# Cross-attention's scores and weighted values in three split products, and FFN's norm in one VectorE step, in a hybrid decoder layer

## The diff under test

Cross-attention's queries, keys, probabilities and values are each kept as a high part, which ACT writes, and a rest, which VectorE writes; scores and weighted values call `mm3` in place of `mm`. Queries, probabilities and values are split from PSUM; keys are split from `kx` in SBUF. The orders of ACT and VectorE between the query projection and the output projection are rewritten around the new steps. Before FFN, VectorE multiplies by root and gain in one step, after the root; the diagonal is gone and the turn is a transpose by the identity. Left out below: the names of semaphores and buffers.

```diff
...
@@ -217,8 +219,9 @@
         own(ctx, "gap_x", D)
         px_ = own(ctx, "px", XH * 2 * NMEM)
         px = px_.rearrange("p (h t m) -> p h t m", t=2, m=NMEM)
-        qx_ = own(ctx, "qx", KD * T)
-        qx, gain_pre = v3(qx_, T), qx_[:, 0:D]
+        with ExitStack() as stage:
+            qx_high = v3(stage.enter_context(nc.sbuf_tensor("qx_high", [P, KD * T], F32R))[:, :], T)
+        gain_pre = own(ctx, "gain_pre", KD * T)[:, 0:D]
         own(ctx, "gap0", A_AT - 7 * D - 2 * D)
         w_late = [pair(ctx, f"w{i}", HALF, 256) for i in range(2)]
         with ExitStack() as stage:
@@ -227,9 +230,14 @@
             w_wo += [pair(stage, "wo2", HALF, 256), w_kx]
         with ExitStack() as stage:
             y_high = v3(stage.enter_context(nc.sbuf_tensor("y_high", [P, 8 * T], F32R))[:, :], T)
-            ptx = own(stage, "ptx", XH * 2 * T).rearrange("p (h m t) -> p h m t", m=2, t=T)
+            qx_rest = v3(stage.enter_context(nc.sbuf_tensor("qx_rest", [P, KD * T], F32R))[:, :], T)
             y_rest = v3(stage.enter_context(nc.sbuf_tensor("y_rest", [P, 8 * T], F32R))[:, :], T)
-            y_split = [y_high, y_rest]
+            y_split = kx_split = ptx_split = [y_high, y_rest]
+        qx_split = [qx_high, qx_rest]
+
+        def vx_split(m, cs):
+            return [vx_high[:, m, cs], flat(w_wo[0][m])[:, cs]]
+
         act_high = v3(ctx.enter_context(nc.sbuf_tensor("act_high", [P, NFF * T], F32R))[:, :], T)
         own(ctx, "gap1", 3 * 8 * T - NFF * T)
         w_late += [pair(ctx, f"w{i}", HALF, 256) for i in range(2, HALF_BUFS)]
...
@@ -954,9 +961,11 @@
 
                 o = v3(pe_open(pe, f"xs{h}", h)[:, :], NMEM)
                 moved(pe, f"q{h}")
+                pe.wait_ge(S["kx_rest"], h + 1)
                 for m in range(2):
                     for k in range(2):
-                        last = mm(o[:, m, :], qx[:, 2 * h + k, m * P:(m + 1) * P], kx[:, 2 * h + k, :], k == 0, k == 1)
+                        last = mm3(o[:, m, :], [x[:, 2 * h + k, m * P:(m + 1) * P] for x in qx_split],
+                                   [x[:, 2 * h + k, :] for x in kx_split], k == 0, k == 1)
                 last.then_inc(full[h], 1)
 
             for i in range(N_WQ):
@@ -983,7 +992,8 @@
                 for d in range(2):
                     for m in range(2):
                         c0 = h * XD + d * P
-                        last = mm(o[:, d, :], vx[:, m, c0:c0 + P], ptx[:, h, m, :], m == 0, m == 1)
+                        last = mm3(o[:, d, :], vx_split(m, slice(c0, c0 + P)),
+                                   [x[:, 2 * h + m, :] for x in ptx_split], m == 0, m == 1)
                 last.then_inc(full[h], 1)
             def ox_arrives(kt):
                 if kt % 2 == 0:
@@ -995,10 +1005,9 @@
                     i = 2 * m + half
                     o = v3(pe_open(pe, f"fft{i}", i)[:, :], P)
                     pe.wait_ge(S["xn_ready"], i + 1)
-                    pe.wait_ge(S["diag_ready"], m + 1)
                     for k in range(4):
                         c = 4 * half + k
-                        last = mm(o[:, k, :], xtmp[:, m, c * P:(c + 1) * P], diag[:, m, :])
+                        last = nc.tensor.transpose(o[:, k, :], xtmp[:, m, c * P:(c + 1) * P], const("ident"))
                     last.then_inc(full[i], 1)
 
             split_token_major(2 * S_WO, "wo", (4, 5, 6, 7), ox_split, range(KD), 6, ox_arrives,
@@ -1271,8 +1280,8 @@
                 o = wait_full(act, f"wkv{i}")
                 c0 = 512 * ((i - 4) // 2)
                 act.wait_ge(S["mem_col"], 2)
-                a.activation(vx[:, i % 2, c0:c0 + 512], o[:, :], ACT.Copy,
-                             scale=mem_col[:, i % 2:i % 2 + 1]).then_inc(free_of(f"wkv{i}"), 1)
+                a.activation(vx_high[:, i % 2, c0:c0 + 512], o[:, :], ACT.Copy,
+                             scale=mem_col[:, i % 2:i % 2 + 1]).then_inc(S["vx_high"], 1)
 
             split = [0]
 
@@ -1587,27 +1596,47 @@
                                      scale=rst_pre[:, m:m + 1], accum_out=xsum[:, 2 * h + m:2 * h + m + 1])
                 e.then_inc(free_of(f"xs{h}"), 1)
 
-            for i in range(N_WQ):
-                highs(H_WQ + 6 + 2 * i)
-                project(f"q{i}", qx[:, 2 * i:2 * i + 2, :])
-                if i > 1:
-                    x_exp(i - 2)
-            x_exp(XH - 2)
-            x_exp(XH - 1)
-            for h in range(XH):
-                project(f"xp{h}", ptx[:, h])
-                if h == 1:
-                    values_evac(6)
-                    values_evac(7)
-                    highs(H_WO + 4)
+            def q_high(i):
+                high_of_bank(f"q{i}", qx_high[:, 2 * i:2 * i + 2, :]).then_inc(S["qx_high"], 1)
+
+            def k_high(i):
+                moved(act, f"wkv{i}")
+                wait_full(act, "wout3")
+                a.activation(kx_split[0][:, 2 * i:2 * i + 2, :], kx[:, 2 * i:2 * i + 2, :],
+                             ACT.Copy).then_inc(S["kx_high"], 1)
+
+            def p_high(h):
+                high_of_bank(f"xp{h}", ptx_split[0][:, 2 * h:2 * h + 2, :]).then_inc(S["ptx_high"], 1)
+
+            highs(H_WQ + 6)
+            q_high(0)
+            k_high(0)
+            highs(H_WQ + 7)
+            q_high(1)
+            highs(H_WQ + 8)
+            k_high(1)
+            k_high(2)
+            highs(H_WQ + 9)
+            x_exp(0)
+            q_high(2)
+            highs(H_WQ + 10)
+            k_high(3)
+            x_exp(1)
+            highs(H_WQ + 11)
+            q_high(3)
+            highs(H_WQ + 12)
+            x_exp(2)
+            x_exp(3)
+            p_high(0)
+            p_high(1)
+            values_evac(6)
+            values_evac(7)
+            p_high(2)
+            p_high(3)
+            highs(H_WO + 4)
             for h in range(XH):
                 high_of_bank(f"xo{h}", ox_split[0][:, 2 * h:2 * h + 2, :]).then_inc(S["high_ready"], 1)
             first = 2 * S_FIN
-
-            def fft_diag(m):
-
-                act.wait_ge(S["pre_root"], 4 + 2 * m + 2)
-                a.activation(diag[:, m, :], const("ident"), ACT.Copy, scale=rst_pre[:, m:m + 1]).then_inc(S["diag_ready"], 1)
 
             def fft_high(i):
                 m, half = i // 2, i % 2
@@ -1620,7 +1649,6 @@
                 pre_part(1, m, 1.0 / D, "eps6")
                 pre_square(1, m, 1)
                 pre_root(1, m, 1.0 / D)
-                fft_diag(m)
 
             highs(first + 2)
             post_root(1, "wo", 0)
@@ -2036,6 +2064,15 @@
                 v.scalar_tensor_tensor(Sm[:, h, 0:P], o[:, 0:P], q_col[:, 0:1], Bz[:, h, P:T], ALU.mult, ALU.add)
                 v.scalar_tensor_tensor(Sm[:, h, P:P + T], o[:, P:P + T], q_col[:, 1:2], Bz[:, h, :], ALU.mult,
                                        ALU.add).then_inc(free_of(f"sc{h}"), 1)
+
+            def values_rest(i):
+
+                o = wait_full(dve, f"wkv{i}")
+                dve.wait_ge(S["vx_high"], i - 3)
+                m, c0 = i % 2, 512 * ((i - 4) // 2)
+                high, rest_ = vx_split(m, slice(c0, c0 + 512))
+                v.scalar_tensor_tensor(rest_, o[:, :], mem_col[:, m:m + 1], high.bitcast(F32), ALU.mult,
+                                       ALU.subtract).then_inc(free_of(f"wkv{i}"), 1)
 
             def y_rest(turn, g_):
                 dve.wait_ge(S["high_ready"], HIGHS["y"] + turn + 1)
@@ -2104,6 +2141,7 @@
             dve.wait_ge(S["s5_sig"], 4)
             v.tensor_tensor(yT[:, 0:2, :], z5, z5b, ALU.mult).then_inc(S["s5_out"], 1)
             rests(H_LATE + 3)
+            values_rest(4)
             moved(dve, "mb_o")
             group_gain(3, "mb")
             dve.wait_ge(S["rw_rstd"], 1)
@@ -2111,6 +2149,7 @@
             v.tensor_tensor(flat(Yrw), flat(Yrw), Pm_[:, 0:512], ALU.mult).then_inc(S["rw_tail"], 1)
             y_rest(1, 3)
             rests(H_LATE + 4)
+            values_rest(5)
             group_gain(0, "s5")
             dve.wait_ge(S["rw_tail"], 1)
             for j in range(2):
@@ -2148,10 +2187,12 @@
 
             def pre_gain(m):
 
+                dve.wait_ge(S["pre_root"], 4 + 2 * m + 2)
                 for half in range(2):
-                    cs = slice(half * 512, (half + 1) * 512)
-                    dve.wait_ge(S["x_new"], 4 + 2 * m + half + 1)
-                    v.tensor_tensor(xtmp[:, m, cs], xres[:, m, cs], gain_pre[:, cs], ALU.mult).then_inc(S["xn_ready"], 1)
+                    i, cs = 2 * m + half, slice(half * 512, (half + 1) * 512)
+                    dve.wait_ge(S["x_new"], 4 + i + 1)
+                    v.scalar_tensor_tensor(xtmp[:, m, cs], xres[:, m, cs], rst_pre[:, m:m + 1], gain_pre[:, cs],
+                                           ALU.mult, ALU.mult).then_inc(S["xn_ready"], 1)
 
             def rest_of_bank(tag, i, out, high, scale=None):
 
@@ -2193,13 +2234,55 @@
                 dve.wait_ge(S["x_inv"], h + 1)
                 v.tensor_tensor(px[:, h], px[:, h], spread(sm, NMEM), ALU.mult).then_inc(S["x_prob"], 1)
 
```

(59 more changed lines are left out.)

## What the kernel has to compute

```python
def rms_norm(x, g):
    xf = x.astype(jnp.float32)
    y = xf * lax.rsqrt(jnp.mean(xf * xf, axis=-1, keepdims=True) + RMS_EPS)
    return (y * g.astype(jnp.float32)).astype(x.dtype)
...
def cross_attention(h, mem_n, wq, wkv, wo):
    ...
    q = (h @ wq).reshape(bsz, seq, XA_HEADS, XA_HEAD_DIM)        
    kv = (mem_n @ wkv).reshape(bsz, m, 2, XA_HEADS, XA_HEAD_DIM)
    s = jnp.einsum('blhd,bmhd->bhlm', q, kv[:, :, 0]).astype(f32) * XA_HEAD_DIM ** -0.5
    probs = jax.nn.softmax(s, axis=-1)
    o = jnp.einsum('bhlm,bmhd->blhd', probs, kv[:, :, 1].astype(f32)).reshape(bsz, seq, D_MODEL)
    return o @ wo
...
def swiglu(h, w_in, w_out):
    gu = h @ w_in
    return (jax.nn.silu(gu[..., :D_FF]) * gu[..., D_FF:]) @ w_out
```

## Where the time went without the edit

| | before |
|---|---|
| median of 3 runs | 480.02 us (479.83 to 480.71) |
| profiled execution | 479.55 us, its span 477.7 us |
| TensorE busy (PE) | 467.7 us, 98% |
| its weight loads (PEld) | 407.4 us, 85% |
| VectorE busy (DVE) | 345.0 us, 72% |
| ACT busy | 272.5 us, 57% |
| granted TensorE clock, mean | 0.997 |
| DMA, mean share of 16 engines | 165 GB/s over 78.91 MB |

### Profiler output for the unedited kernel

How to read it: one execution, slowest core, us unless ns; L and a number is a source line. 1 busy time by engine, 2 the same in 40 slices (tenths; PEclk the granted TensorE clock), 3 DMA queues, 4 the chain that set the end, 5 groups by cost and what they waited for, 6 DMA issues and landing times.

```text
span 477.7 us, 8231 instructions
## 1 busy us (share of the span) xinstructions
PE 467.7 (98%) x3330; PEld 407.4 (85%) x3330; DVE 345.0 (72%) x482; ACT 272.5 (57%) x448; POOL 108.4 (23%) x75
## 2 busy tenths in 40 slices
PE   9999999999999999999999999999999999999995
PEld 6999888988889887889998887888888888888884
DVE  3999999999789987887564747766767777642234
ACT  5778884426334557589366657555555555553332
POOL 0005327793566610000000000000000000444450
PEclk9999999999999999999999999999999999999998
DMA  7884428221411226274633622565554555455502
GB/s 268 331 326 158 173 89 325 69 95 55 149 56 54 90 89 263 90 263 165 233 101 145 238 91 88 184 227 197 206 200 177 176 185 189 169 206 213 185 0 89
DMA packets 12697, 78.91 MB, mean 165 GB/s; under 512 B 1487, under 2 KB 2164, under 8 KB 4084
## 3 DMA queue, kind: packets, MB, share of 16 engines
q1 hardware_dynamic: 12660, 78.39, 45.4%
HBM read 77.33 MB, written 1.84 MB: 166 GB/s over the span
## 4 chain that ended last, share of the span: by engine, by line
PE 74%; DVE 4%; issue 0%; DVEq 0%; ACT 0%
PE bank L415 73%; DVE h L1956 1%; DVE wm_rest L386 1%; DVE wk_rest L386 0%; PE bank L943 0%; PE bank L974 0%; DVE arena L1978 0%; PE bank L653 0%; DVE arena L1899 0%; DVE arena L1969 0%; DVE arena L1979 0%; DVE arena L1927 0%; DVE arena L1925 0%; DVE arena L1898 0%; DVE xres L2146 0%
## 5 line engine op out<-in xcount | busy, mean ns | idle before, releaser
L415 PE MATMUL bank<-h,w_high 128*128 128x512 f32 (+1 forms) x392 | 120.7, 373 | 0.0
L380 ACT ACTIVATE w_high<-ring 128x1024 fp32r<-128x1024 f32 x63 | 66.2, 1058 | 61.2 <-PE bank L415 57.0
L386 DVE TENSOR_TENSOR w_rest<-ring,w_high 128x1024 fp32r<-128x1024 f32 x51 | 63.2, 1245 | 48.8 <-ACT w_high L380 48.6
L415 PE MATMUL bank<-h,w_rest 128*128 128x256 f32 x320 | 89.6, 280 | 0.0
L415 PEld LDWEIGHTS bank<-h,w_high 128*128 128x128 f32 x392 | 68.8, 188 | 13.6 <-issue 0.5
L386 POOL TENSOR_TENSOR w_rest<-ring,w_high 128x1024 fp32r<-128x1024 f32 x7 | 16.8, 2400 | 256.5 <-ACT w_high L380 256.5
L415 PEld LDWEIGHTS bank<-h,w_rest 128*128 128x128 f32 x320 | 60.5, 189 | 0.0
L386 DVE TENSOR_TENSOR w_rest<-third_slot,w_high 128x1024 fp32r<-128x1024 f32 x27 | 32.7, 1223 | 27.3 <-ACT w_high L380 27.2
L415 PE MATMUL bank<-arena 64*64 64x64 f32 (+6 forms) x786 | 50.2, 253 | 2.2 <-POOL arena L1116 1.1
L415 PEld LDWEIGHTS bank<-arena 64*64 64x64 f32 (+3 forms) x786 | 41.8, 144 | 11.3 <-issue 4.6
L415 PE MATMUL bank<-h,we_high 128*128 128x256 f32 x256 | 47.2, 287 | 1.2 <-DVE we_rest L386 0.8
(11 more groups left out here) (346 smaller groups left out, 1038.7 us busy)
## 6 DMA issues: line engine op xcount, KB each, us to landing
ring<-weights SPq DMA_DIRECT2D x49, 1024.0 KB, 4.8
third_slot<-weights SPq DMA_DIRECT2D x15, 1024.0 KB, 4.8
gain<-gains SPq DMA_DIRECT2D x3, 512.0 KB, 5.8
cst<-consts SPq DMA_DIRECT2D x1, 1216.0 KB, 8.6
par<-params SPq DMA_DIRECT2D x1, 1168.0 KB, 10.6
kx<-x_t SPq DMA_DIRECT2D x2, 512.0 KB, 5.7
ring<-weights SPq DMA_DIRECT2D x2, 512.0 KB, 6.6
vx<-mem_t SPq DMA_DIRECT2D x1, 1024.0 KB, 10.0
```

The source lines that it names most:

```text
L380: nc.scalar.activation(split_half(i)[0], raw_half(i), ACT.Copy).then_inc(S["w_high"], 1)
L386: e.tensor_tensor(rest_, raw_half(i), high.bitcast(F32), ALU.subtract).then_inc(rest_done(i)[0], 1)
L415: return nc.tensor.matmul(out_, lhsT, rhs, start=start, stop=stop, skip_group_check=True)
```

## Forecast, written ahead of the run

TensorE was taken to bound the kernel where the change acts, busy 68.98 of 69.00 us. 2.4 + 0.9 + 0.3 = 3.6 us, with nothing put back, gave 476.4 us, range 475.4 to 477.7.

## Measured

Change in run time: -0.63%.

| | before | after |
|---|---|---|
| median | 479.83 us (479.32 to 480.71, 7 runs) | 476.68 us (476.41 to 478.74, 7 runs) |
| ratio, 95% interval | | 0.9937 (0.9922 to 0.9951) |
| profiled execution, its span | 479.55 us, 477.7 us | 476.77 us, 474.9 us |

A forecast was written before the change was run, and what follows sets the result against it.

The forecast's parts named there:

- The attention term: Cross-attention's scores and weighted values: twelve split products at 1.42 us replace 1.72 us a head, 2.4 us gained.
- the price of the rest of the last head's queries: Before the last head's scores: this rest directly follows its projection and costs about what its evacuation costs already.
- The first turn: FFN's first block: eight transposes (1.04 us) replace sixteen 128x128 records (2.02 us), gaining 0.9 us.
- The second turn: FFN's second block: VectorE's gain step must follow the root, delaying the operand; the shorter turn wins only about 0.3 us.
- The strongest way to the other side: Reordered evacuations: TensorE waits half a microsecond at ten points, before heads and late weight splits; 481.4 us, slower chance 0.03.

## Afterwards

### Why the prediction was right, and which terms were too large

The forecast was 476.4 us (range 475.4 to 477.7), by 3.6 us taken from TensorE and from the 480.02 us of the first three runs; 476.68 us was measured, 3.0 us under the kernel before by the ratio (2.4 to 3.7), and the trace puts 3.04 us into the three places that were named: cross-attention's products and the two turns ahead of FFN. None of the three terms was too small, so no errors cancelled among them; one thing outside the sum was luck, and is told below.

**The main cause.** Around cross-attention TensorE was busy 68.98 of 69.00 us before, so time taken from it there was the kernel's time. A head's four plain float32 products took 1.72 to 1.73 us, and twelve split products take 12 x 0.12 = 1.44 us. That shortens the stretch from the first scores to the output projection from 33.05 to 31.09 us. With the split products alone, FFN's norm and turn as before, the stretch was 31.10 us and the kernel took 478.05 us, ratio 0.9964 (0.9950 to 0.9978). With the new orders and splits of ACT and VectorE all in place but plain products, the stretch was 32.85 us, so 1.76 us came back; the other explanation, that the new orders gave the gain, has at most 0.20 us. VectorE's ten further microseconds in this part cost nothing but the wait below: with all of them and plain products the stretch was no longer than before.

**The attention term, forecast 2.4 us, measured 1.96.** The step from product to product was right (0.12 us), but the forecast put twelve of them at 1.42 us, and 12 x 0.12 is 1.44: eight heads at 0.28 to 0.29 us are 2.3 us and not 2.4. What was mis-sized beside that is the price of the rest of the last head's queries, which VectorE writes, forecast as "about what its evacuation costs already": the wait before the last head's scores grew from 0.16 to 0.49 us. Its operand now needs ACT and then VectorE behind the last projection (0.60 and 0.68 us), while the work that covers them, the scores of the head before, shrank to 1.44 us; and a weight rest of 1.23 us stood ahead of it on VectorE. With that weight rest put behind it, the wait was 0.25 us and the stretch 30.86 us.

**The first turn, forecast 0.9 us, measured 0.90.** Eight transposes replace sixteen records between neighbours that wait for nothing: the stretch went from 3.16 to 2.26 us, in each run that had the transposes.

**The second turn, forecast 0.3 us, measured 0.18.** The mechanism was right: the gain step moved behind the root, and TensorE stood still 0.38 us before the transposes. The second half, forecast 0.7 us behind the first, made the transposes last 1.29 us in place of 1.04. Missing was the link behind it. TensorE then stood idle 0.21 us more for the turned block's rest, because a shorter turn doesn't shorten the high part and the rest that follow it (1.26 and 1.35 us for two halves). With only FFN's norm and turn changed that last wait was 0.56 us and the stretch even 0.18 us longer than before; VectorE started the rest 0.35 us later there, and why wasn't found.

**What the forecast didn't price, and where it had luck.** Three variants of the changed kernel (plain products in its order; two VectorE steps exchanged; that and one transpose more), and FFN's norm and turn changed alone, with and without one transpose more, ran FFN's later gate products, which no edit touches, in steps of 353 ns a pair and not 347, which took 2.03 us over about 105 us. The kernel before, the changed kernel and the split products alone all had 347 ns in their profiles, so the comparison of before and after is free of it; the times of the others are not. With only FFN's norm and turn changed the kernel took 481.14 us, 0.24% more than before, of which the longer step is 2.03 us: by the other stretches it is 0.76 us shorter than before. It is not this part as such that brings the longer step, since the changed kernel holds it and has 347 ns, and exchanging two steps of VectorE in the changed kernel brings 353 ns. A transpose more at the turn ahead of these products left it at 353 ns. What picks the step stays open. That the changed kernel kept the shorter one is luck as far as the forecast goes: with those two VectorE steps exchanged it took 478.52 us, above the upper bound of 477.7.

The strongest way to the other side, ten new waits of half a microsecond before heads and late weights, didn't come: the waits are 0.49 us before the last head, and 0.38, about 0.2 and 0.21 us around the second turn, and behind the first scores the profile shows TensorE idle for no weight.

### What to carry to other kernels

Where one engine has no gap at all, price a change by the step from record to record of the form that it will use, taken from a neighbour in the same trace, and then walk every operand's chain at the places where the shortened work was the cover: those waits are the part that is given back (by an estimate from the steps, about 0.45 of the 0.56 us that the forecast of 3.6 lies above the 3.04 of the trace; the others are the 12 x 0.12 taken as 1.42). For differences of a few microseconds, compare stretches between the same records as well as whole times: a later stretch that no edit touched moved by 2.03 us in several variants, enough to turn a small gain into a loss.

### What the runs showed of the hardware

A plain float32 product of 128x256 shows as two records and takes 0.43 us (1.72 us for four), three split `fp32r` products of the same shape 0.36 us; 512 columns of `fp32r` go in steps of 0.227 us (twelve steps from 269.10 to 271.82 us after). The Trainium skill, page "TensorE: Matmul & The Clock Gate", section "Back-to-back issue gap", gives for an isolated gap at full clock N/2.4 + 2.5 ns, which by an estimate would be 109 ns for 256 columns and 216 ns for 512; the trace shows 120 and 227 at a granted clock of 1.00, so here the measurement decides. The section adds that in a stream of weight loads and products the formula counts too much at large N; this stream is 11 ns slower than the formula at 512 columns, not faster.

A stream that alternates 512 and 256 columns, with a weight load before each, had two lasting patterns at the same granted clock: 347 ns a pair, and 353 ns as a mean of 349, 350 and 361 ns in turn. In all eight traces the sixteen pairs of products of the first gate pair ran by the longer one. Behind the transposes of that pair's turn three kernels went over to the shorter and five stayed with the longer, and each then kept to its pattern for over 100 us. In that stretch TensorE shows no idle time in either. The kernels' times suggest that a program can come out with the other one now and then: one of the changed kernel's seven executions took 478.74 us, 2.06 us over the median, and one of the ten with only FFN's norm and turn changed took 479.15 us, 1.99 us under. Those executions have no trace, so this is inferred from the size alone.
